# Constant products on TensorE between the first x tiles, and a later broadcast of the second norm row

## The diff under test

The first norm row is broadcast as before. Then seven products of two constants (`ident` by `upper`, 128 by 128 by 128, float32) go into bank 7, which holds nothing at that point, and four more after tile 0. The broadcast of the second norm row stands behind tile 1 instead of ahead of tile 0. Ahead of tile 3 and of tile 4 stand three more such products into bank 3, after a wait for VectorE's copy of the first norm row. Nobody reads their results.

```diff
             pe.wait_ge(S["grows"], 16)
             broadcast(2, norm_in)
+            def keep_busy(n, bank):
+
+                for _ in range(n):
+                    pe.matmul(ps[:, bank, 0:P], ident[:, :], upper[:, :], start=True, stop=True)
+
+            keep_busy(7, 7)
+            turn_tile(0)
+            keep_busy(4, 7)
+            turn_tile(1)
             pe.wait_ge(S["grows_mem"], 16)
             broadcast(0, mem_in)
-            for i in range(5):
-                turn_tile(i)
+            turn_tile(2)
+            pe.wait_ge(S["g_kept"], 1)
+            keep_busy(3, 3)
+            turn_tile(3)
+            keep_busy(3, 3)
+            turn_tile(4)
             project(16)
```

## The computation

```python
hn = rms_norm(h_res, norm_g[layer])                 # x, 1024 x 1024
proj = hn @ w_in[layer].astype(f32)                 # all columns of the three head groups, with the gates
qkv = silu(causal_depthwise_conv(concat([g_q, g_k, g_v]), conv_w))
o_gdn = gated_delta_rule(...)                       # 6 heads
h_ml = mlstm_chunkwise(...)                         # 6 heads
mem_n = rms_norm(mem, mem_norm_g[layer])            # 256 memory tokens
kv = mem_n @ w_mem_kv[layer].astype(f32)
o_mem = softmax(xq @ mem_k * scale) @ mem_v         # 4 heads
mixed = concat([o_gdn * silu(g_z), h_ml * silu(m_z), o_mem * silu(x_z)])
h_res = h_res + mixed @ w_out[layer].astype(f32)
return rms_norm(h_res, final_norm_g)
```

## Where the time went without the edit

| | before |
|---|---|
| time, median of 3 runs | 586.11 us (585.71 to 588.97) |
| span of the profiled execution | 583.1 us (cores 576.4 to 583.1) |
| TensorE products (PE), busy | 546.7 us, 94% |
| VectorE (DVE), busy | 390.5 us, 67% |
| ScalarE (ACT), busy | 310.0 us, 53% |
| mean granted TensorE clock, core 2 | 0.990 |
| chain that ended last | PE 71%, DVE 15%, DMA 5%, ACT 5%, issue 3% |

### One profiled run, no edit

One profiled execution on the slowest core, in us unless ns is written; L12 is line 12 of the kernel. 1 busy time (PEld: TensorE's weight loads), 2 busy tenths in 40 slices (PEclk: granted clock), 3 DMA queues, 4 the chain that ended last, 5 costly groups with the idle time before them and its releaser, 6 DMA issues.

```text
span 583.1 us, 11983 instructions; the slowest of 8 cores (576.4 to 583.1 us)
## 1 busy us (share of the span) xinstructions
PE 546.7 (94%) x4883; PEld 493.7 (85%) x4883; DVE 390.5 (67%) x987; ACT 310.0 (53%) x646; POOL 45.6 (8%) x76
## 2 busy tenths in 40 slices
PE   6799989999999999999999999999999999998974
PEld 3567789888999888998899988899888998997864
DVE  3876498727536798447974678655789647766784
ACT  4767564327546166561755716368164763456332
POOL 4411100000001001010010100011000110000001
PEclk9998999999999999999999999999999999998998
DMA  7852054730701525200250053400434302414620
GB/s 187 233 168 74 0 154 145 201 98 2 217 1 30 146 60 147 74 1 13 79 146 2 3 153 81 141 6 2 145 87 125 100 1 72 136 31 146 216 73 36
DMA packets 75576, 54.40 MB, mean 93 GB/s; under 512 B 16561, under 2 KB 73728, under 8 KB 75522
## 3 DMA queue, kind: packets, MB, share of 16 engines
q1 hardware_dynamic: 75378, 53.38, 32.4%
q10 hardware_dynamic: 144, 0.26, 0.1%
HBM read 52.32 MB, written 1.31 MB: 92 GB/s over the span
## 4 chain that ended last, share of the span: by engine, by line
PE 71%; DVE 15%; DMA 5%; ACT 5%; issue 3%; SPq 0%; POOL 0%; POOLq 0%; DVEq 0%; ACTq 0%
PE ps L1602 27%; PE ps L1596 24%; DVE w_lo L1058 6%; PE ps L2022 3%; ACT w_hi L743 2%; PE ps L1753 2%; PE ps L1617 2%; DMA w_raw<-in_w_in 2%; DMA x_in<-in_x 2%; PE ps L2035 1%; PE ps L2001 1%; PE ps L2008 1%; DVE block_step L1358 1%; DVE ex L1242 1%; PE ps L1901 1%
## 5 line engine op out<-in xcount | busy, mean ns | idle before, releaser
L1602 PE MATMUL ps<-w_hi,xn_hi 128*128 128x256 f32 x512 | 152.0, 297 | 0.1
L1602 PE MATMUL ps<-w_lo,xn_hi 128*128 128x256 f32 x512 | 147.9, 289 | 0.0
L1602 PE MATMUL ps<-w_hi,xn_lo 128*128 128x256 f32 x512 | 147.7, 288 | 0.0
L1058 DVE TENSOR_TENSOR w_lo<-w_raw,w_hi 128x512 fp32r<-128x512 f32 x172 | 111.5, 683 | 10.3 <-ACT w_hi L743 9.8
L1602 PEld LDWEIGHTS ps<-w_hi,xn_hi 128*128 128x128 f32 x512 | 97.4, 190 | 1.4 <-DVE w_lo L1058 0.8
L1602 PEld LDWEIGHTS ps<-w_lo,xn_hi 128*128 128x128 f32 x512 | 97.5, 190 | 0.3
L1602 PEld LDWEIGHTS ps<-w_hi,xn_lo 128*128 128x128 f32 x512 | 97.3, 190 | 0.6
L1596 PE MATMUL ps<-xn_hi,w_hi 128*128 128x512 f32 (+1 forms) x240 | 90.4, 377 | 1.4 <-DVE w_lo L1058 1.4
L1596 PE MATMUL ps<-xn_lo,w_hi 128*128 128x512 f32 (+1 forms) x240 | 89.7, 374 | 0.0
L1596 PE MATMUL ps<-xn_hi,w_lo 128*128 128x512 f32 (+1 forms) x240 | 89.7, 374 | 0.0
L743 ACT ACTIVATE w_hi<-w_raw 128x2048 fp32r<-128x2048 f32 (+1 forms) x44 | 82.3, 1876 | 7.2 <-DMA w_raw<-in_w_out 5.3
(11 more groups left out here) (330 smaller groups left out, 1041.5 us busy)
## 6 DMA issues: line engine op xcount, KB each, us to landing
w_raw<-in_w_in SPq DMA_DIRECT2D x19, 1024.0 KB, 6.3
w_raw<-in_w_in SPq DMA_DIRECT2D x24, 512.0 KB, 5.4
x_in<-in_x SPq DMA_DIRECT2D x8, 512.0 KB, 9.3
w_raw<-in_w_mem_kv SPq DMA_DIRECT2D x4, 1024.0 KB, 7.8
w_raw<-in_w_out SPq DMA_DIRECT2D x8, 512.0 KB, 4.5
w_raw<-in_w_out SPq DMA_DIRECT2D x4, 640.0 KB, 4.8
x_in<-in_mem SPq DMA_DIRECT2D x2, 512.0 KB, 5.4
w_raw<-in_w_out SPq DMA_DIRECT2D x4, 256.0 KB, 4.9
```

Source lines behind the costliest of these rows:

```text
L1058: ins = dve.tensor_tensor(low, w_raw[at], w_hi[at].bitcast(F32), ALU.subtract)
L1602: return pe.matmul(dst, (xh, xh, xl)[term][:, k, :], (wh, wl, wh)[term][:, k, :], start=(j == 0), stop=(j == UNIT - 1))
```

## Expected

VectorE and a late weight slot were taken to bound the head, TensorE everything from the first key product at 33.69 us; the terms summed to 0 to -0.5 us, giving 585.9 us, range 584.0 to 587.7.

## Timing with the edit

Change in run time: +0.65%.

The changed kernel took 591.9 us (589.51 to 621.64, 7 runs) against 586.11 us before (584.43 to 588.97, 7 runs). The two medians lie 5.8 us apart. The ratio is 1.0065, with a 95% interval of 1.0036 to 1.0093: slower by 0.65%, or 3.8 us.

What follows compares the result with a forecast made beforehand.

Steps and rivals of the forecast that it cites:

- Little or nothing is to be had in the head, since VectorE and a weight slot set its pace: Head: a warm clock shortens early tile turns by about 0.9 us each, little on the path; sum 0 to -0.5 us.
- The gate products save about 1.6 us off the path: Gate products at 25.5 us: 0.63 us each, 0.40 if warm, about 1.6 us for eight; little on the path.
- The added products fit in idle time: Head, TensorE: seven added products cost about 3 us cold and end near 9.0 us, when tile 0 is ready.
- from there TensorE sets the pace and is warm in both kernels: From the first key product, at 33.69 us whatever the clock was, TensorE sets the pace, warm before and after.
- The one way to slower is a cold broadcast of the second row behind tile 1, 587.5 us: Head: with a cold clock the second norm row ends at 19.8 us, delaying tile 2; 587.5 us, slower chance 0.07.
- A delay of 2.5 us: Head, cold case: tile 2, which began at 17.26 us in the kernel before, begins 2.5 us later.
- the gap of 1.38: VectorE's 1.38 us wait for tile 4's rounded copy, after 26.18 us; claimed to take part of tile 2's delay.

## Looking back

### Why the prediction was wrong

The kernel became 0.65% slower (591.9 us; the prediction said 585.9, range 584.0 to 587.7, and gave slower by over 0.5% a chance of 0.07). **The main cause is the supply of TensorE's instructions, not anything that the added products compute.** The 17 products are 68 instructions more on TensorE's queue, which is fetched from memory in packets of 16 KB (39 packets, 0.64 MB; 9,984 instructions, so 256 a packet). They move every later packet edge to another place of the program, and at some of the new places the next packet comes too late. With 68 waits in their stead, and neither products nor a new order, the kernel took 591.84 us against 588.3 us before on the same chip, ratio 1.004 (1.001 to 1.007). With the whole change and 188 more waits, 256 instructions in all, it took 589.09 us against 588.3, ratio 1.0008 (0.9978 to 1.0039). As a mean of the eight cores' spans, over all those runs, that is 585.1 and 581.7 us against 580.8 before: 4.3 us slower with 68 instructions more, and 0.9 with 256. Between two marks in the program, near 188 and 480 us, the kernel with 68 waits has 292.0 us, the changed kernel 293.2, the change with 188 waits 288.5 and the kernel before 288.5.

The edges can be seen in the traces. Number TensorE's instructions from 0 in order of their start: in the changed kernel 4,917 products, 4,917 weight loads and 150 instructions of the sequencer. The six profiles (the two kernels, the two just named, the kernel before with 256 waits, and the change with its products cut to one column) have 54 idle stretches of TensorE over 0.25 us after 70 us that are put down to "issue". Every one of them stands ahead of an instruction whose number leaves 188 when it is divided by 256: the gap near 228 us ahead of number 3,516 and the one near 451 us ahead of number 7,612, in all three kernels with 68 instructions more, and those of the kernel before ahead of 3,260 and 6,076. (A gap of 1.29 us near 65 us is of another kind. It is in the kernel before too, and with 188 or 256 waits the profile puts it down to ScalarE.)

The Trainium skill, "Runtime: NRT & Kernel Launch", section "Instruction fetch mechanics", says that the instruction memory is refilled in 16 KiB blocks of 256 instructions, each over a DMA queue, and that the cost of crossing a block's end is "mostly hidden". The block size agrees with this trace. The cost is hidden here at most of the edges, and not at the few where a gap stands: the longest is 2.25 us (near 455 us, with 68 waits).

Where the 4.7 us between the marks (293.2 less 288.5) come from, as means over eight cores:
- Near 228 us TensorE stands still for 1.38 us (0.51 to 1.99). Small products use instructions quickly: the 256 ahead of the gap take 5.15 us (4.1 us near 451), where the 256 up to the edge at about this time take 7.9 us in the kernel before. A weight slot is on its way (DMA share 0.96), and the packet with the next instructions starts only 3.1 to 4.6 us after the first of those 256. In six of the eight cores with 188 waits, where the DMA engines have been loaded for 1 us at most when it starts, the packet for number 3,516 starts between 1.1 us before the first of its 256 and 0.2 us after. The packet itself takes 0.9 to 1.0 us, no longer than others. It comes too late, and the engine goes on 1.2 to 1.6 us after it has landed.
- Near 451 us the same costs 0.93 us (up to 1.81).
- Near 293 us TensorE waits 1.08 us (0.61 to 2.17) for a weight split of VectorE. The shifted packet now falls on the small transfer that brings the blocks of the inverse: on core 5 the transfer is issued at 272.97 us, the packet starts at 274.3, and the next step follows at 276.57, 3.6 us later instead of 2.18. Over the eight cores this takes 3.6 to 3.9 us instead of 2.15 to 2.62, and VectorE, which handles its work in order, waits for it and comes late with everything behind. Nothing but the transfer's own 1,040 packets and instruction packets is on the DMA engines from its issue until then. Its last packet ends 2.6 to 3.1 us after the issue, and 1.6 us in all 24 core profiles of the kernels with no instructions more or 256 (the next issue follows after 2.15 to 2.62). In the three kernels with 68 more the instruction packet falls on it in all 24, and 23 of them take 3.4 to 4.7 us.
- The clock takes the rest, by an estimate that counts half of each half-clock stretch as lost. It is at half speed for 3.4 us near 230 us in five cores, and for 6.8 us near 452 us in two: (5 x 1.7 + 2 x 3.4) / 8 = 1.9 us.

These are 5.3 us; the kernel before has 0.4 us of its own idle in the stretch (four "issue" gaps of 0.30 to 1.04 us on three cores, and a wait of 0.9 us for VectorE on one), which leaves 4.9 for the 4.7 measured.

The small transfer in SyncE's timeline, and the wait for it among VectorE's waits, in the changed kernel, core 5:

```profile
272.97 0.37 SPq L579 DMA_DIRECT2D cut<-by_rows  x1
276.57 0.46 SPq L583 DMA_DIRECT2D b_pairs<-cut  x1
```

```profile
DVE block_step L1358 <- DMA b_pairs<-cut: 1.6, 1, 1.6
```

The same issues with 188 waits added to the changed kernel, core 5, where VectorE has no such wait:

```profile
268.89 0.37 SPq L579 DMA_DIRECT2D cut<-by_rows  x1
271.07 0.46 SPq L583 DMA_DIRECT2D b_pairs<-cut  x1
```

Point by point:
- *Little or nothing is to be had in the head, since VectorE and a weight slot set its pace.* Right, as far as it can be measured. The clock rose at about 10 us and a tile then took 1.06 us instead of 1.97, yet VectorE's gap ahead of tile 4 grew to 2.77 us behind ScalarE's 3.38 us wait for the slot. With the change and 188 waits, the transpose of the parameter rows begins at 34.6 us, and with 256 waits and no change at 34.6 us too (means of eight cores).
- *The gate products save about 1.6 us off the path.* Only in part. On core 5 the first eight took 2.0 us instead of 3.6, as forecast. Behind 3.87 us of idle the clock had fallen again: the tile at 30.05 us took 1.78 us, and three of the last four gate products 0.63 us each. On core 0 the clock had fallen at 21.6 us, and the first eight took 0.63 us each for the most part. None of it reached the first key product, which begins at 32.9 us (32.1 before, means of eight cores).
- *The added products fit in idle time.* Right for the array and wrong for the kernel. This is the step that failed: each product was priced by its time in the engine, and the prediction then took all that follows the head as unchanged ("from there TensorE sets the pace and is warm in both kernels"). It never counted the 68 instructions, and of what it took as unchanged, the stretch between 188 and 480 us became 4.7 us longer.
- *The one way to slower is a cold broadcast of the second row behind tile 1, 587.5 us.* (A delay of 2.5 us less the gap of 1.38 would be 587.2.) That was not what happened: the row took 1.98 us, warm. It does happen when the products are cut to one column (3.78 us, with tile 2 begun at 18.06 us right behind it), and the gaps further on are there as well.
- *The clock.* A theory that the burst in the head upset the clock later falls: with 68 waits and no burst there are half-clock stretches near 228 us (two cores) and 455 us (one), and with the burst and 188 waits no core has one between 60 and 530 us. The low clock follows the gaps, though not every one: on core 3 of the changed kernel the gap near 228 us is 1.73 us and the clock stays up.

Not settled: the last 100 us. Half-clock stretches near 535 us come and go in all kernels of both kinds, and one profile of each can't price them. Also open is the 0.9 to 1.2 us a core by which the two kernels with 256 instructions more are slower than the kernel before. And what holds the instruction packet back when weights load is read from its start times in the traces; no run moved the weights to try it.

### What to carry to other kernels

An instruction added to a queue of thousands moves every later packet edge, also when it costs nothing where it stands. Before a change early in a kernel is judged, look for new "issue" gaps in places that it doesn't touch, and compare it with the old kernel plus the same number of instructions as idle waits. A change and its displacement can be told apart with waits that are already met: as many as the change adds, and as many as make up a whole packet. Where a gap lands in a dense row of small products while weights load, a few such waits ahead might be worth more than the change itself; no run here tried that for a gain.
